# Earlier loads and one more place for the first expert weights of an encoder layer

## The edit

The last two blocks of `w_out` are multiplied by halves: two units of block 2, two of block 3, and again. Seven expert units instead of five are issued between the loads of the output weights: unit 5 as two half pieces, unit 6 into a place that the squares for the norm held. Unit 7 takes the half of `ml` (the low part of the merged input) that is free four units before the end. The two places in `A0` are filled ahead of the one that waits for the router's logits. The first pair has 21 places, taken in the order in which they come free, until it is back at the ring of 16 (from unit 43 on). The router's logits of block 2 move from between two output units to behind the last one, where four idle-time matmuls (`keep_busy(4)`) were. At the end the last four adds and stores go by halves of 512 columns.

```diff
@@ -67,7 +67,8 @@
 B_SS = INDEX["SS", 0]
 UNITS = ([(b, ku) for b, blk in enumerate(BLOCKS[:B_SS]) for ku in range(blk[2])]
          + [(B_SS, 0), (B_SS + 1, 0), (B_SS, 1), (B_SS + 1, 1)]
-         + [(b, ku) for b, blk in enumerate(BLOCKS) if b > B_SS + 1 for ku in range(blk[2])])
+         + [(b, ku) for b, blk in enumerate(BLOCKS) if B_SS + 1 < b < B_OUT + 2 for ku in range(blk[2])]
+         + [(B_OUT + f, ku) for h in (0, 2) for f in (2, 3) for ku in (h, h + 1)])
 NU = len(UNITS)
 LAST = [max(n for n, (b, _) in enumerate(UNITS) if b == x) for x in range(len(BLOCKS))]
 
@@ -105,7 +106,9 @@
 PU = 2 * NEU
 NBUF = 16
 
-EXTRA = range(16, 20)
+EXTRA = (5, 6, 18, 19, 20, 26)
+
+TAKES = [x for x in range(48) if x not in (5, 18, 19, 20, 26)]
 
 EARLY = 92
 
@@ -114,7 +117,7 @@
 
 def ring(U):
 
-    return U - len(EXTRA)
+    return U - sum(x < U for x in EXTRA)
 
 
 def view(t, off, dims, p0=0, parts=P):
@@ -231,9 +234,9 @@
         xn = at("xn", "A3", 0, [P, TT, D])
         assert OFF["A4"] - OFF["A3"] == 8 * K1
 
-        xsq = at("xsq", "XH", 0, [P, TT, 2, 512])
+        xsq = at("xsq", "A2", 4 * K1, [P, TT, 512])
         xnT = at("xnT", "A1", 0, [P, KT, S])
-        rc = at("rc", "E", 0, [P, 2 * P])
+        rc = at("rc", "E", 4 * K1, [P, 2 * P])
         xo = at("xo", "A0", 0, [P, TT, D])
         gT = at("gT", "A1", 0, [P, KT, 2 * SLOTS])
         hT = at("hT", "A2", 0, [P, 4, 2 * SLOTS])
@@ -244,14 +247,17 @@
         ysb = at("ysb", "E", 0, [P, 2, 512])
         selw = at("selw", "E", 4 * K1, [P, 2, TT, 2 * SLOTS])
         WTs = at("WTs", "E", 6 * K1, [P, 2, TT, P])
+        pieces = [at("piece0", "E", 0, [P, UW // 2]), at("piece1", "A2", 0, [P, UW // 2])]
         buf = [at(f"buf{i}", r, o * K1, [P, UW]) for i, (r, o) in enumerate(
-            [("GA", 0), ("GA", 8), ("GB", 0), ("GB", 8), ("XH", 8)]
+            [("GA", 0), ("GA", 8), ("GB", 0), ("GB", 8), ("XH", 8), ("XL", 0)]
             + [("raw", 8 * ((NU - 3 + i) % RAW)) for i in range(3)]
             + [(r, 8 * ((NU - 3 + i) % SPL)) for i in range(3) for r in ("hi", "lo")]
-            + [("XL", 0), ("XL", 8)])]
+            + [("XL", 8)])]
         assert len(buf) == NBUF and PU % NBUF == 0
         extra = [at(f"extra{i}", r, o * K1, [P, UW]) for i, (r, o) in enumerate(
-            [("XH", 0), ("A1", 8), ("A0", 0), ("A0", 8)])]
+            [("XH", 0), ("A0", 0), ("A0", 8), ("A1", 8)])]
+
+        extra = [None] + extra + extra[:1]
         NL = NG + NE
         wr = at("wr", "C", 4 * P, [P, KT, NL])
         rb = at("rb", "C", 4 * (P + KT * NL), [P, NL])
@@ -517,17 +524,25 @@
                     sp.dma_start(rcs[:], io["router_rows"]).then_inc(r_load, 16)
                     sp.dma_start(n2f[:], io["norm2_features"]).then_inc(r_load, 16)
                     sp.dma_start(n2g[:], io["norm2_pairs"]).then_inc(r_load, 16)
-                if 0 <= n - EARLY < 5:
-                    if n == EARLY:
+                if 0 <= n - EARLY < 7:
+                    u = n - EARLY
+                    if u == 0:
                         sp.wait_ge(m_ready, 4)
-                    sp.dma_start(buf[n - EARLY][:], source(0, n - EARLY)).then_inc(landed2[n - EARLY], 16)
+                    if u < 5:
+                        sp.dma_start(buf[u][:], source(0, u)).then_inc(landed2[u], 16)
+                    elif u == 5:
+                        for i in range(2):
+                            sp.dma_start(pieces[i][:], source(0, u)[:, UW // 2 * i:UW // 2 * (i + 1)]
+                                         ).then_inc(extra_landed[0], 16)
+                    else:
+                        sp.dma_start(extra[1][:], source(0, u)).then_inc(extra_landed[1], 16)
                 if n == last("GLU", 1) + 7:
                     sp.wait_ge(s_ready, 2)
                     for tt in range(TT):
                         sp.dma_start(xn[:, tt], io["x"][tt * P:(tt + 1) * P]).then_inc(x_back, 16)
 
             def load(q, U):
-                sp.dma_start(buf[ring(U) % NBUF][:], source(q, U)).then_inc(landed2[ring(U) % NBUF], 16)
+                sp.dma_start(buf[(U - 6) % NBUF][:], source(q, U)).then_inc(landed2[(U - 6) % NBUF], 16)
 
             def experts(p):
                 def units(q):
@@ -535,27 +550,24 @@
                         sp.wait_ge(unit_used, q * PU + (NU + p * NP * PU + U - NBUF + 1))
                         load(q, U)
                 if p == 0:
-                    for U in range(5, PU):
-                        if U < 8:
-                            sp.wait_ge(lo_ready, NU - 3 + U - 4)
-                        elif 8 <= U < 14:
-                            sp.wait_ge(unit_used, NU - 3 + (U - 8) // 2 + 1)
-                        elif U == EXTRA[0]:
-                            sp.wait_ge(ssq_out, 8)
-                        elif U == EXTRA[1]:
+                    for U in range(7, PU):
+                        if U == 7:
+                            sp.wait_ge(unit_used, NU - 4)
+                        elif U < 11:
+                            sp.wait_ge(lo_ready, NU - 3 + U - 7)
+                        elif U < 17:
+                            sp.wait_ge(unit_used, NU - 3 + (U - 11) // 2 + 1)
+                        elif U < 20:
+                            sp.wait_ge(unit_used, NU)
+                        elif U == 20:
                             sp.wait_ge(logits, 1)
-                        elif U == EXTRA[2]:
-                            sp.wait_ge(unit_used, NU)
-                        elif EXTRA[-1] < U < 36:
-                            sp.wait_ge(unit_used, NU + U - 20 + 1)
-                        elif U >= 36:
-                            sp.wait_ge(unit_used, NU + U - NBUF + 1)
+                        else:
+                            sp.wait_ge(unit_used, NU + TAKES[U - 21] + 1)
                         if U in EXTRA:
-                            sp.dma_start(extra[U - 16][:], source(0, U)).then_inc(extra_landed[U - 16], 16)
-                        elif U < 16:
-                            sp.dma_start(buf[U][:], source(0, U)).then_inc(landed2[U], 16)
+                            i = EXTRA.index(U)
+                            sp.dma_start(extra[i][:], source(0, U)).then_inc(extra_landed[i], 16)
                         else:
-                            load(0, U)
+                            sp.dma_start(buf[ring(U) % NBUF][:], source(0, U)).then_inc(landed2[ring(U) % NBUF], 16)
                     with sp.Fori(1, NP - 1) as q:
                         units(q)
                     for U in range(PU):
@@ -563,8 +575,8 @@
                         if U < NEU + 16:
                             load(NP - 1, U)
                         else:
-                            sp.dma_start(buf[ring(U) % NBUF][:].rearrange("p (a c) -> p a c", a=2),
-                                         source(NP - 1, U, True)).then_inc(landed2[ring(U) % NBUF], 16)
+                            sp.dma_start(buf[(U - 6) % NBUF][:].rearrange("p (a c) -> p a c", a=2),
+                                         source(NP - 1, U, True)).then_inc(landed2[(U - 6) % NBUF], 16)
                 else:
                     with sp.Fori(0, NP) as q:
                         units(q)
@@ -579,10 +591,14 @@
             overflow(sp, again)
             for r in range(4):
                 half, tt = divmod(r, 2)
-                sp.wait_ge(added, 4 * NE - 3 + r)
-                sp.dma_start(io["out"][tt * P:(tt + 1) * P, 1024 * half:1024 * half + 1024],
-                             xo[:, tt, 1024 * half:1024 * half + 1024]).then_inc(stored, 16)
-            sp.wait_ge(stored, 16 * 4)
+                for h in range(2):
+                    if h:
+                        sp.wait_ge(added, 4 * NE - 3 + r)
+                    else:
+                        sp.wait_ge(tail_added, r + 1)
+                    c = 1024 * half + 512 * h
+                    sp.dma_start(io["out"][tt * P:(tt + 1) * P, c:c + 512], xo[:, tt, c:c + 512]).then_inc(stored, 16)
+            sp.wait_ge(stored, 16 * 8)
 
         N_SLOAD = 5
 
@@ -819,7 +835,7 @@
                 for f in range(3):
                     if n == LAST[B_OUT + f] + 1:
                         turn_new_x(f)
-                    if n == LAST[B_OUT + f] + 3:
+                    if f < 2 and n == LAST[B_OUT + f] + 3:
                         router_logits(f)
                 if n in (OTA, OTB):
                     x = int(n == OTB)
@@ -836,7 +852,7 @@
 
             spare = 2 * ((B_OUT + 2) % 2)
             evacuated(pe, B_OUT + 2)
-            keep_busy(4, spare)
+            router_logits(2)
             turn_new_x(3)
             keep_busy(3, spare)
             router_logits(3)
@@ -879,9 +895,8 @@
                     if half or tt == 0:
                         pe.wait_ge(added, 4 * NE - 4 + (r - 1 if half else 0))
                     for h in range(2):
-                        ins = mm([acc, mis][tt][:, h], WTs[64 * h:64 * h + 64, 1, tt], ysb[64 * h:64 * h + 64, half],
-                                 start=True, stop=True)
```

(37 more changed lines are left out.)

## What the kernel has to compute

```python
x = x + hybrid_mixer(xn, ...)            # ends in merged @ w_out, 2048 x 2048
xn2 = rmsnorm(x, norm2[l])
x = x + hier_moe(xn2, ...)
# hier_moe, after a router on tf @ w_rg and tf @ w_re:
for e in range(N_EXPERTS):               # 16
    hid = jax.nn.silu(t @ w1[e]) * (t @ w3[e])
    out = out + combine[:, e:e + 1] * (hid @ w2[e])
```

## Baseline

| what | before |
|---|---|
| median of the timed runs | 1607.78 us |
| the profiled execution's own time, and its span | 1610.26 us, 1608.5 us |
| TensorE (PE) busy | 1517.4 us, 94% of the span |
| HBM read | 521.05 MB |
| share of the DMA engines and rate, 560 to 600 us | 0.56, 184 GB/s |
| the same, 640 to 660 us | 0.53, 183 GB/s |
| the same, 680 to 700 us | 1.02, 417 GB/s |
| the same, 1000 to 1300 us | 1.01, 427 GB/s |
| chain that ended last | PE 71%, DMA 21% |

### Its profile

How to read it: one execution, slowest core, us unless ns; L and a number is a source line. 1 busy time by engine, 2 the same in 40 slices (tenths; PEclk the granted TensorE clock), 3 DMA queues, 4 the chain that set the end, 5 groups by cost and what they waited for, 6 DMA issues and landing times.

```text
span 1608.5 us, 20541 instructions
## 1 busy us (share of the span) xinstructions
PE 1517.4 (94%) x8440; PEld 862.7 (54%) x8440; DVE 633.7 (39%) x666; ACT 386.5 (24%) x463; POOL 216.9 (13%) x209
## 2 busy tenths in 40 slices
PE   7999999999999999999999998988988989989986
PEld 7978888888778888853433333223223224224221
DVE  6779885888994664321111210110110111111111
ACT  6346555874345443201000000000000000000000
POOL 0567858820000000000000000000000000000000
PEclk9999999999999999999999999999999999999999
DMA  8684447457577658799999999999999999999997
GB/s 295 214 205 132 131 141 207 132 157 214 160 212 227 236 185 295 274 399 423 426 427 426 427 427 428 427 427 427 428 428 427 428 428 427 427 428 428 426 427 328
DMA packets 156631, 527.31 MB, mean 328 GB/s; under 512 B 42624, under 2 KB 53504, under 8 KB 107920
## 3 DMA queue, kind: packets, MB, share of 16 engines
q1 hardware_dynamic: 156560, 526.33, 84.6%
HBM read 521.05 MB, written 5.18 MB: 327 GB/s over the span
## 4 chain that ended last, share of the span: by engine, by line
PE 71%; DMA 21%; DVE 3%; POOL 2%; ACT 1%; SPq 1%; issue 1%; DVEq 0%; ACTq 0%; POOLq 0%
DMA buf<-in_w 21%; PE acc L945 18%; PE acc L595 10%; PE acc L597 10%; PE acc L596 10%; PE acc L939 9%; PE mis L869 4%; PE acc L897 3%; PE mis L710 1%; DVE wlo L1292 1%; SPq L530 1%; ACT whi L1026 1%; PE mis L758 1%; PE mis L802 1%; PE acc L629 0%
## 5 line engine op out<-in xcount | busy, mean ns | idle before, releaser
L945 PE MATMUL acc<-buf,gT 128*64 128x512 f32 x2048 | 473.5, 599 | 35.3 <-DMA buf<-in_w 34.8
L945 PEld LDWEIGHTS acc<-buf,gT 128*64 128x64 f32 x2048 | 134.2, 136 | 357.5 <-issue 245.8
L1292 DVE TENSOR_TENSOR wlo<-raw,whi 128x2048 fp32r<-128x2048 f32 x100 | 244.9, 2449 | 138.6 <-ACT whi L1026 136.9
L1026 ACT ACTIVATE whi<-raw 128x2048 fp32r<-128x2048 f32 x100 | 196.8, 1968 | 269.4 <-PE acc L597 245.4
L939 PE MATMUL acc<-buf,hT 128*64 128x512 f32 x928 | 211.0, 597 | 21.3 <-DMA buf<-in_w 12.4
L595 PE MATMUL acc<-whi,xh 128*128 128x512 f32 x448 | 179.3, 400 | 0.0
L597 PE MATMUL acc<-whi,xl 128*128 128x512 f32 x448 | 175.1, 391 | 0.0
L596 PE MATMUL acc<-wlo,xh 128*128 128x512 f32 x448 | 174.8, 390 | 0.0
L939 PEld LDWEIGHTS acc<-buf,hT 128*64 128x64 f32 x928 | 66.0, 136 | 146.5 <-issue 107.7
L1673 DVE TENSOR_TENSOR hid<-sgm,acc 128x512 f32<-128x512 f32 x16 | 11.0, 688 | 325.5 <-PE acc L945 325.5
L1650 DVE TENSOR_TENSOR xo<-acc,xo 128x1024 f32<-128x1024 f32 x60 | 73.5, 1225 | 141.0 <-PE acc L897 141.0
(11 more groups left out here) (293 smaller groups left out, 1664.3 us busy)
## 6 DMA issues: line engine op xcount, KB each, us to landing
buf<-in_w SPq DMA_DIRECT2D x380, 1024.0 KB, 26.1
raw<-in_w_in SPq DMA_DIRECT2D x64, 1024.0 KB, 5.3
raw<-in_w_out SPq DMA_DIRECT2D x16, 1024.0 KB, 5.0
raw<-in_w_attn_up SPq DMA_DIRECT2D x8, 1024.0 KB, 5.7
raw<-in_w_ssm_up SPq DMA_DIRECT2D x8, 1024.0 KB, 5.0
Tm<-lag_scratch SPq DMA_DIRECT2D x64, 64.0 KB, 4.6
raw<-in_w_glu SPq DMA_DIRECT2D x4, 1024.0 KB, 6.3
extra<-in_w SPq DMA_DIRECT2D x4, 1024.0 KB, 15.1
```

Of the source, the lines that this page charges most:

```text
L945: ins = mm(acc[64 * h:64 * h + 64, int(w == "w3")], gT[:, 2 * k + i, SLOTS * e2:SLOTS * e2 + SLOTS], b[:, 1024 * i + 512 * h:1024 * i + 51 ...
L1026: a(whi[:, n % SPL], raw[:, n % RAW], ACT.Copy).then_inc(hi_ready, 1)
L1292: tt_(wlo[:, n % SPL], raw[:, n % RAW], whi[:, n % SPL].bitcast(F32), ALU.subtract).then_inc(lo_ready, 1)
```

## Timing with the edit

Change in run time: -0.13%.

The changed kernel took 1606.66 us (median of 20 runs, 1604.35 to 1609.54 us), the kernel before 1609.11 us (20 runs, the first three among them). The ratio is 0.9987, with a 95% interval of 0.9981 to 0.9993: 2.45 us faster by the medians, 1.96 us by the means, 1.1 to 3.1 us by the interval. The profiled execution of the changed kernel was its slowest one (1609.54 us), that of the kernel before took 1610.26 us.

The account below looks back on a forecast made before the run. The prediction took the expert loads in the DMA queue to set the end. Its terms, 1.6 + 1.05 + 0.7 = 3.4 us, gave 1604.4 us, with 1602.2 to 1606.9 us in 8 cases of 10.

Parts of the forecast that it names:

- The likeliest outcome named: For the whole kernel: faster by over 0.2%, chance 0.50; within 0.2% had 0.43 and slower 0.07.
- The DMA queue sets the end: From about 680 us DMA engines hardly rest; the end moves by their queue's lead in the first pair and tail savings.
- 3 loads moved forward, 7.4 us: Before 680 us: three loads at 2.45 us each are worth 7.4 us only if places are there, which they are not.
- Loads and place bring 1.6 us: In the first pair, back at 16 places by unit 43: 1.6 us of gain survives.
- What counts is the one place more: At the first expert units: earlier loads stand waiting; 21 places instead of 20 give at most 2.45 us.
- Experts start 1.05 us earlier: After the output blocks: moving block 2's logits saves 1.85 us less 0.8 us, and place-bound loads follow.
- The tail by halves saves 0.7 us: At the kernel's end: the last add, 1.22 us, starts sooner and the last store is half as large, saving 0.7 us.
- The other side: Extra loads delay output weights by 2.45 us twice, experts start later, place and tail return 2 us: 1611 us; slower 0.07.

## Review

### Why the prediction was right in direction, off in size and wrong on the tail

The main cause of the measured 2.45 us: the expert loads and TensorE's start on the experts come forward by some 3.5 us, and the halved tail gives about 1 us or more of that back. With the tail whole again and all else kept, the kernel took 1605.09 us, 3.5 us less than the kernel before by the ratio (0.9978, 0.9970 to 0.9987). By the means of the runs, with two standard errors, the new order of the output blocks alone brings 1.3 us (0.8 us), the earlier loads and the new places on top of it 2.0 us (1.1 us), and the halved tail costs 1.15 us (1.16 us).

The forecast was 1604.4 us from 1607.78 us, 3.4 us faster, as the sum of 1.6 us (loads and place), 1.05 us (earlier start) and 0.7 us (tail). The measured 1606.66 us lie in the range given, 1602.2 to 1606.9 us, but 2.3 us above the forecast; 1.3 us of that come from the base, as the kernel before took 1609.11 us over 20 runs and 1607.78 us over the three known then. The likeliest outcome named, faster by over 0.2%, did not come: it was 0.13%. That the gain came out near the forecast is in part luck: the first two terms came out larger than forecast, and the third had the wrong sign.

- *The DMA queue sets the end, and 3 loads moved forward, 7.4 us, can't come through for want of places.* Right. Against the first load of the output weights, unit 20 landed 9.9 us sooner than before and unit 26 only 3.6 us sooner, and from 692.5 to 695 us the DMA engines rested at a share of 0.05, waiting for TensorE to use up the first expert unit. (The recurrence of 117.7 us, which gives 2.45 us a unit, is that of pairs one apart, not two.)
- *Loads and place bring 1.6 us.* About right in sum: the changed kernel with its tail whole was 2.0 us faster by the mean than the new order alone, give or take 1.1 us; the profiles, the short first gather taken off, say 1.7 to 2.3 us (the gather of the last pair, a mark deep in the stretch in which TensorE waits for units, came 3.4 to 4.0 us sooner than before, 1.7 us of that with the order alone).
- *What counts is the one place more.* Not borne out. With units 21 to 25 held as 20 places would hold them the kernel took 1607.23 us, with the three loads issued late 1607.66 us, against 1606.66 us: each seems to lose about half a microsecond, and neither loss is clear of the runs' spread. The two may in part stand in for each other. The prediction also read the low rates at 705 and 740 us (318 and 393 GB/s) as loads that wait for a place, though the share of the DMA engines was 1.00 and 0.99 there. In the kernel before, the first load behind an expert unit took 7.7 us to land, 3 us more than a load in an empty queue (4.7 us): it queued for the engines, and the earlier loads took that queue away.
- *Experts start 1.05 us earlier.* The mechanism was right and the size too small: the first gather came 1.87 to 1.91 us sooner after the first load of the output weights in every kernel with the new order, and 1.3 us (by the means) to 1.7 us (by the trace) of that came through to the end. The prediction charged 0.8 us for the logits behind the last output unit; from that unit's last matmul (675.17 and 674.38 us) to the gather it became only 0.51 us longer (11.47 to 11.98 us). The output units before it lost 2.39 us instead of the 1.85 us of the logits; 0.30 us of the difference is TensorE's wait at the turning of block 2, which is gone (it is busy 20.00 of the 20 us to 660 us, before 19.70).
- *The tail by halves saves 0.7 us: the add starts sooner and the last store is half as large.* This is the step that failed, in sign too. In the profiles it cost 1.0 to 1.9 us: from the last expert unit to the end of the span, the four with whole stores took 10.2 to 10.3 us and the four with halves 11.3 to 12.1 us. Another 0.37 us is behind the span, the part of the recorded time that was 1.73 to 1.91 us in every run with four stores and 2.09 to 2.27 us in every run with eight. The half add started 1.16 us behind its scatter, like the whole one (1.17 us), because TensorE multiplies both halves side by side: their last matmuls end 0.01 us apart. The last store was issued 0.43 us behind the last add instead of 0.03 us, since one issue before it held SyncE for 1.08 us, and with half the bytes it took 4.4 us to land, not 3.6 us. The times alone don't settle the sign: with the tail whole the changed kernel was 1.15 us faster by the mean, give or take 1.16 us, and the same halves put alone on the kernel before took 1609.26 us against 1608.99 us (ratio 0.9993 to 1.0011).
- *The other side, output weights delayed by the extra loads:* it did not happen, as the 20.00 us of TensorE show.

The two profiles add up. The gather of the last pair came 4.03 us sooner after the first load of the output weights, from there to the last unit 0.10 us more were gained, the tail gave 1.33 us back, and 1.60 us were lost ahead of that load by a fall of the clock that the change has no part in: this leaves the 1.2 us between the spans. Without that chance loss and with the 0.37 us behind the span it is 2.4 us; 2.45 us were measured by the medians and 1.96 us by the means. Two profiles of code that is equal up to the tail differ by 1.0 us at that gather and by 2.1 us at the last unit, so this says that no large term is missing, and not more.

Not settled is how far the later places, those of units 36 to 42, share in the 2 us. With them and the order, but loads late, 20 places and the tail whole, the kernel took 1606.31 us (ratio 0.9983, 0.9974 to 0.9992): by the means 1.2 us of the 2 us are there without the early loads and the place more, though the profile of that kernel shows hardly more than the order alone.

### What to carry to other kernels

Loads moved forward by 7.4 us brought some 2 us here, as much as the places and the consumer's first steps let through. Follow the issue and the landing of single units across the first steps of the consumer, and compare with the time of a load in an empty queue, to see whether a load waits for a place or for the engines. Bringing forward what the consumer waits for moves places and loads alike, and here it was worth nearly as much as the loads. Halving the last store pays only if its first part becomes ready sooner and the last part lands sooner. Both can be read from the trace; here the halves became ready together, and the last one landed later.

### What the runs showed of the hardware

The last 256 KB store took 4.4 to 5.2 us to land, though one with nothing in front of it took 2.1 us and the last of 512 KB 3.6 us. The packets in the traces show a part of the reason. In all four kernels with eight stores, what is left of the last store starts just as a 16 KB packet of another queue ends, the one that the profile lists as `instruction`. In the changed kernel the last 2 KB packet of the store ends at 1605.45 us, the instruction packet at 1605.86 us, and the store's last packet, of 4 bytes, starts at 1605.85 us; with the halves alone on the kernel before, eight packets of 2 KB were left, and there the store took 5.2 us. In the four kernels with four stores no packet of a store starts there. That the one waits for the other is read from these times and was not tested, and why they meet only with eight stores is open.

From the last packet (1605.87 us) to the landing (1606.89 us) another 1.02 us passed in the changed kernel, with no packet moving from 1606 us on; before the change it was some 0.4 us (1607.63 to 1608.07 us). By the Trainium skill, "DMA: Bandwidth & Descriptors", section "Anatomy of one DMA — SWDGE (gpsimd) path", which tells it of DMAs that GpSimd issues, most of a transfer's fixed cost is the confirmation that the last byte has landed, heaviest where the target is HBM. The traces agree that a wait follows the last packet of these stores, which SyncE issues; they don't show what it consists of, nor why it grew.

Landings were uneven where the queue had run empty or nearly so: in the changed kernel unit 25 landed 4.6 us after unit 24, where 2.45 us is usual; with the three moved loads issued late again the queue never ran dry there, and units 21 to 26 landed 2.4 to 2.5 us apart. Why is open.

The first gather took 5.56 or 5.57 us in three profiles and 6.69 to 6.79 us in five. TensorE is partly idle while the router runs (busy 1.78 us of the 2.5 us from 682.5 us on in the changed kernel), and the granted clock then falls to 0.50, the lower of its two levels, 1.2 GHz. In the changed kernel it was still 0.54 from 690 to 692.5 us, in the kernel with the new order of the output blocks alone it was back at 1.00, that is 2.4 GHz. With it the late gather, that of the last pair, moved by 1.0 us between two kernels that are equal up to there. By the Trainium skill, "TensorE: Matmul & The Clock Gate", Part 1, activity releases the lower clock; the traces agree, the clock rose during the gather. Differences of 1 us between single profiles of this kernel mean little for that reason.

The same clock goes with much of the spread of the runs. Of 35 runs of the kernel before, the 14 whose mean granted clock was 0.999 or more took 1606.29 to 1608.71 us, the other 21 took 1608.34 to 1611.29 us.
